# Cross-attention values as two blocks of 512 columns

## What was changed

The values become two blocks, `val0` and `val1`, each of 512 columns. One of their weight units is one k chunk of 512 columns, so a block has eight units, and a matmul moves 512 weight columns. The order of blocks becomes q0, val0, q1, q2, q3, val1; half of `val1` (four units) stands ahead of the second head's transposes and half behind the third's. ScalarE and VectorE copy and split whole banks of 512 columns, with the thresholds of the semaphores to match. What is left out below is the load's source and its two forms, and counts of semaphores.

```diff
                                     "gate2_0", "gate2_1", "gate2_2", "branch2_0", "branch2_1", "branch2_2", "gate2_3", "branch2_3")]
     order += [(f"out{c}", "full") for c in range(4)]
     order += [(f"kv{c}", "full") for c in range(4)]
-    for c in range(4):
-        order += [(f"q{c}", "full"), (f"kv{4 + c}", "full")]
+    order += [("q0", "full"), ("val0", "wide"), ("q1", "full"), ("q2", "full"), ("q3", "full"), ("val1", "wide")]
     order = [(n, "branch" if n.startswith("branch") else kind) for n, kind in order]
     order += [(f"o{c}", "full") for c in range(4)]
     ups, downs = [[(f"up{q}_{c}", "full") for c in range(4)] for q in range(4)], [
...
 UNIT, UNITS = {}, []
 for _name, _kind in BLOCKS:
     UNIT[_name] = len(UNITS)
-    UNITS += [(_name, n) for n in range(4 if _kind == "full" else 1)]
+    UNITS += [(_name, n) for n in range({"full": 4, "wide": 8, "branch": 1}[_kind])]
 NUNIT = len(UNITS)
 RING = 9
 UW = 2 * BW
...
 
 
 def units_of(name):
-    return 1 if name.startswith("branch") else 4
+    return 1 if name.startswith("branch") else 8 if name.startswith("val") else 4
 
 
 def is_last(u):
...
                 s, used = psum_set(name)
                 if used:
                     pe.wait_ge(gemm_free[s], 2 * used)
-                u0, units, kcs = first_unit(name), units_of(name), 2
+                u0, units, kcs = first_unit(name), units_of(name), 1 if kind == "wide" else 2
                 for un in range(units):
                     u = u0 + un
                     w_at = lambda W, k, c, m: W[:, u % RING, k * BW + c:k * BW + c + m]
-                    nt = {"fm": 2, "tm": n // P}[kind]
+                    nt = {"fm": 2, "tm": n // P, "wide": n // P}[kind]
                     first = True
                     for reg in range(nt):
                         for k in range(kcs):
...
                                 o = G[s][reg][:, 0:n]
                                 ops = ((w_at(WHi, k, reg * P, P), hi(kc)), (w_at(WHi, k, reg * P, P), lo(kc)),
                                        (w_at(WLo, k, reg * P, P), hi(kc)))
+                                start = kc == 0
+                                ends = last
+                            elif kind == "wide":
+                                o = G[s][reg][:, :]
+                                tok = slice(reg * P, reg * P + P)
+                                w_hi, w_lo = WHi[:, u % RING, :], WLo[:, u % RING, :]
+                                ops = ((hi(kc)[:, tok], w_hi), (lo(kc)[:, tok], w_hi), (hi(kc)[:, tok], w_lo))
                                 start = kc == 0
                                 ends = last
                             else:
...
 
                 for c in range(4):
                     gemm(f"q{c}", *H, ready=h_ready if c == 0 else None, ready_at=8)
-                    if c < 3:
-                        gemm(f"kv{4 + c}", *mmin, kind="tm", n=MEM)
                     if c == 0:
+                        gemm("val0", *mmin, kind="wide", n=MEM)
                         norm_tokens(1, M[3]).then_inc(ms_done, 1)
                     if c == 2:
                         pe.wait_ge(*of_layer(at["kt_ready"], 8))
...
                 def attn_out(h, k):
                     if k == 0:
                         pe.wait_ge(*of_layer(at["pt_ready"], 2 * h + 2))
-                        pe.wait_ge(*of_layer(at["vm_ready"], (2, 4, 8, 8)[h]))
+                        pe.wait_ge(*of_layer(at["vm_ready"], (2, 2, 4, 4)[h]))
                         if h < 2:
                             pe.wait_ge(*of_layer(at["p_exp"], 12 + 4 * h))
                         if h == 3:
...
                 attn_transposes(0)
                 attn_scores(1)
                 attn_scores(2)
-                block = parts("kv7", *mmin, kind="tm", n=MEM)
-                some(block, 2)
+                block = parts("val1", *mmin, kind="wide", n=MEM)
+                some(block, 4)
                 attn_transposes(1)
                 attn_scores(3)
                 attn_out(0, 0)
...
                     act.wait_ge(*of_layer(at["mmx"], k + 1))
                     do(act.activation(MMhi[:, k, :], MMX[:, k, :], ACT.Copy), at["mm_hi"])
 
-                def kv_copy(c):
+                def keys_copy(c):
                     for b, bank, free in banks(f"kv{c}"):
-                        if c < 4:
-                            do(act.activation(KThi[:, 2 * c + b, :], bank[:, 0:MEM], ACT.Copy), at["kqv_hi"])
-                        else:
-                            do(act.activation(VMhi[:, b, (c - 4) * BW:(c - 3) * BW], bank[:, 0:BW], ACT.Copy), at["kqv_hi"])
+                        do(act.activation(KThi[:, 2 * c + b, :], bank[:, 0:MEM], ACT.Copy), at["kqv_hi"])
+
+                def values_copy(c):
+                    for b, bank, free in banks(f"val{c}"):
+                        do(act.activation(VMhi[:, b, 512 * c:512 * c + 512], bank[:, :], ACT.Copy), at["kqv_hi"])
 
                 squares(1, "norm_xattn")
                 act.wait_ge(*of_layer(at["mm_ready"], 8))
                 for c in range(4):
-                    kv_copy(c)
+                    keys_copy(c)
                 def exponentials(h, ts=range(TT)):
                     if h >= 2:
                         act.wait_ge(*of_layer(at["pt_done"], 2 * (h - 1)))
...
                         exponentials(0)
                     for b, bank, free in banks(f"q{c}"):
                         do(act.activation(Qhi[:, 2 * c + b, :], bank[:, :], ACT.Copy), at["kqv_hi"])
-                    if c < 3:
-                        kv_copy(4 + c)
                     if c == 0:
+                        values_copy(0)
                         factors(1)
 
                 def transposed(h):
...
                 transposed(2)
                 exponentials(3, (2, 3))
                 out_hi(0)
-                kv_copy(7)
+                values_copy(1)
                 out_hi(1)
                 transposed(3)
                 out_hi(2)
...
                     s = psum_set(f"q{c}")[0]
                     for b in range(2):
                         k = 2 * c + b
-                        dve.wait_ge(*of_layer(at["kqv_hi"], QUERIES_AT(c) + b + 1))
+                        dve.wait_ge(*of_layer(at["kqv_hi"], QUERIES_AT[c] + b + 1))
                         stt(Qlo[:, k, :], G[s][b][:, :], 1.0, Qhi[:, k, :].bitcast(F32), ALU.mult, ALU.subtract, at["q_ready"])
                         dve.nop().then_inc(gemm_free[s], 1)
 
                 def values_low(c):
-                    s = psum_set(f"kv{4 + c}")[0]
+                    s = psum_set(f"val{c}")[0]
                     for b in range(2):
-                        cols = slice(c * BW, (c + 1) * BW)
-                        dve.wait_ge(*of_layer(at["kqv_hi"], VALUES_LOW_AT(c) + b + 1))
-                        stt(VMlo[:, b, cols], G[s][b][:, 0:BW], 1.0, VMhi[:, b, cols].bitcast(F32), ALU.mult, ALU.subtract, at["vm_ready"])
+                        cols = slice(c * 512, (c + 1) * 512)
+                        dve.wait_ge(*of_layer(at["kqv_hi"], VALUES_LOW_AT[c] + b + 1))
+                        stt(VMlo[:, b, cols], G[s][b][:, :], 1.0, VMhi[:, b, cols].bitcast(F32), ALU.mult, ALU.subtract, at["vm_ready"])
                         dve.nop().then_inc(gemm_free[s], 1)
 
                 def transposed_low(h):
...
 
                 for c in range(4):
                     keys_low(c)
-                for c in range(3):
-                    queries_low(c)
-                    values_low(c)
+                queries_low(0)
+                values_low(0)
+                queries_low(1)
+                queries_low(2)
                 maxima(0)
                 normalise(0)
                 queries_low(3)
...
                 transposed_low(2)
                 normalise(3)
                 out_lo(0)
-                values_low(3)
+                values_low(1)
                 out_lo(1)
                 transposed_low(3)
                 out_lo(2)
```

More of the change, by code:

```diff
@@ L182 @@
     mlstm_mex_ready=1, mlstm_within=4, s5_xp_zero=2, s5_ct_ready=2, s5_bt_ready=4, s5_sq=2, s5_tanh=2,
-    s5_val_ready=2, mghi_ready=8, attn_mm_hi=8, sq_ready=24, attn_kqv_hi=24, attn_kt_ready=8, attn_q_ready=8, attn_vm_ready=8,
+    s5_val_ready=2, mghi_ready=8, attn_mm_hi=8, sq_ready=24, attn_kqv_hi=20, attn_kt_ready=8, attn_q_ready=8, attn_vm_ready=4,
     attn_p_exp=16, attn_pt_hi=8, attn_pt_ready=8, attn_ohi_ready=8, up_relu=32, up_hi=32, hx_ready=8, h_ready=24, hg_decay_ready=5,
@@ L419, in build @@
         Qhi, Qlo = MG_R, YS_R[:, 16:24, :]
-        QUERIES_AT, VALUES_LOW_AT = (lambda c: 8 + 4 * c), (lambda c: 10 + 4 * c)
+        QUERIES_AT, VALUES_LOW_AT = (8, 12, 14, 16), (10, 18)
         VMhi, VMlo = (YS_R[:, 4 * n:4 * n + 4, :].rearrange("p a b -> p (a b)").rearrange("p (m c) -> p m c", m=2) for n in range(2))
@@ L541, in _ @@
                         src = rows(w_in[L], COL["gates"] + int(name[4]) * D + int(name[6]) * BW)
+                    elif name.startswith("val"):
```

(8 more changed lines are left out.)

## What the kernel has to compute

```python
def cross_attention(h, mem_n, w_q, w_kv, w_o):
    bsz, s, _ = h.shape
    q = (h @ w_q).reshape(bsz, s, XATTN_HEADS, XATTN_HD)      # 4 heads of 256
    k, v = jnp.split(mem_n @ w_kv, 2, axis=-1)
    k = k.reshape(bsz, -1, XATTN_HEADS, XATTN_HD)
    v = v.reshape(bsz, -1, XATTN_HEADS, XATTN_HD)
    scores = jnp.einsum('bshd,bmhd->bhsm', q, k).astype(jnp.float32) * (XATTN_HD ** -0.5)
    p = jax.nn.softmax(scores, axis=-1).astype(v.dtype)
    o = jnp.einsum('bhsm,bmhd->bshd', p, v).reshape(bsz, s, D_MODEL)
    return o @ w_o
```

## Baseline

| what | us |
|---|---|
| median of three runs | 2004.21 |
| the profiled execution, its time | 2003.37 |
| the profiled execution, its span | 2001.6 |
| TensorE busy (PE) | 1972.8 (99%) |
| TensorE on the chain that ended last | 90% of the span |
| ScalarE / VectorE / GpSimd busy | 910.9 / 939.4 / 1066.0 |
| TensorE's waits for others in 500 to 650 us | 1.0 (gemm, for VectorE's work_split) and 0.8 (mix, for VectorE's work) |
| TensorE's two longest waits of the run | 5.5 (for a DMA, at the start) and 2.2 (for VectorE's merged, from 11 to 13.3 us) |

### One profiled run, no edit

One profiled execution on the slowest core, in us unless ns is written; L12 is line 12 of the kernel. 1 busy time (PEld: TensorE's weight loads), 2 busy tenths in 40 slices (PEclk: granted clock), 3 DMA queues, 4 the chain that ended last, 5 costly groups with the idle time before them and its releaser, 6 DMA issues.

```text
span 2001.6 us, 32348 instructions
## 1 busy us (share of the span) xinstructions
PE 1972.8 (99%) x12683; PEld 1646.9 (82%) x12683; DVE 939.4 (47%) x1434; ACT 910.9 (46%) x1563; POOL 1066.0 (53%) x1348
## 2 busy tenths in 40 slices
PE   8999999999999999999999999999999999999998
PEld 7788788878988888888897878888798888888886
DVE  6756888845134321211257578877631532211212
ACT  6744554345445442423356546353554544333323
POOL 4554544845834545546465445467477344645451
PEclk9999999999999999999999999999999999999999
DMA  6322223323422333333333232333344133333322
GB/s 181 111 75 74 80 80 91 99 92 103 142 88 78 98 96 96 99 95 100 96 96 80 70 85 79 81 95 86 101 137 123 58 95 95 100 96 97 99 95 74
DMA packets 200500, 190.82 MB, mean 95 GB/s; under 512 B 23386, under 2 KB 198044, under 8 KB 199964
## 3 DMA queue, kind: packets, MB, share of 16 engines
q1 hardware_dynamic: 200348, 188.76, 32.1%
HBM read 184.51 MB, written 3.15 MB: 94 GB/s over the span
## 4 chain that ended last, share of the span: by engine, by line
PE 90%; DVE 6%; ACT 2%; DMA 1%; issue 1%; SPq 0%; POOL 0%; DVEq 0%; ACTq 0%
PE gemm L626 82%; PE mix L626 7%; DVE work L1707 2%; DVE work L1698 1%; DMA small<-in_s_log_step_dram 1%; DVE work_split L1707 1%; ACT work L1620 0%; DVE s_small L2318 0%; DVE work L1702 0%; DMA w_raw<-in_w_in_dram 0%; ACT w_hi L1234 0%; DVE h_lo L1707 0%; DVE merged L1707 0%; DVE work L1813 0%; DVE work L1704 0%
## 5 line engine op out<-in xcount | busy, mean ns | idle before, releaser
L619 POOL TENSOR_TENSOR w_lo<-w_raw,w_hi 128x256 fp32r<-128x256 f32 x672 | 551.8, 821 | 908.1 <-ACT w_hi L1234 907.7
L626 PE MATMUL gemm<-work_split,w_hi 128*128 128x512 f32 (+1 forms) x2048 | 599.5, 376 | 4.9 <-DVEq L1755 2.8
L626 PE MATMUL gemm<-h_hi,w_hi 128*128 128x512 f32 x1440 | 570.9, 396 | 0.0
L620 POOL TENSOR_TENSOR w_lo<-w_raw,w_hi 128x256 fp32r<-128x256 f32 x672 | 564.1, 839 | 0.0
L626 PE MATMUL gemm<-h_lo,w_hi 128*128 128x512 f32 x1440 | 560.9, 389 | 0.0
L626 PE MATMUL gemm<-h_hi,w_lo 128*128 128x512 f32 x1440 | 560.8, 389 | 0.0
L1234 ACT ACTIVATE w_hi<-w_raw 128x512 fp32r<-128x512 f32 x672 | 382.4, 623 | 229.4 <-DMA w_raw<-in_mlp_w_dram 186.1
L626 PEld LDWEIGHTS gemm<-work_split,w_hi 128*128 128x128 f32 x2048 | 375.5, 188 | 75.8 <-issue 3.2
L626 PE MATMUL gemm<-work_split,w_lo 128*128 128x512 f32 (+1 forms) x1024 | 384.9, 376 | 0.0
L626 PEld LDWEIGHTS gemm<-h_hi,w_hi 128*128 128x128 f32 x1440 | 270.3, 188 | 60.3 <-issue 3.4
L626 PEld LDWEIGHTS gemm<-h_lo,w_hi 128*128 128x128 f32 x1440 | 270.5, 188 | 57.0 <-issue 2.9
(11 more groups left out here) (310 smaller groups left out, 1714.6 us busy)
## 6 DMA issues: line engine op xcount, KB each, us to landing
w_raw<-in_mlp_w_dram SPq DMA_DIRECT2D x256, 256.0 KB, 2.7
w_raw<-in_w_in_dram SPq DMA_DIRECT2D x224, 256.0 KB, 2.7
w_raw<-in_xattn_w_kv_dram SPq DMA_DIRECT2D x64, 256.0 KB, 3.0
w_raw<-in_w_branch_dram SPq DMA_DIRECT2D x32, 256.0 KB, 2.6
w_raw<-in_w_out_dram SPq DMA_DIRECT2D x32, 256.0 KB, 2.7
w_raw<-in_xattn_w_q_dram SPq DMA_DIRECT2D x32, 256.0 KB, 2.7
w_raw<-in_xattn_w_o_dram SPq DMA_DIRECT2D x32, 256.0 KB, 2.7
work<-in_x_dram SPq DMA_DIRECT2D x4, 512.0 KB, 6.4
```

The costliest lines, as they stand in the source:

```text
L619: pool.tensor_tensor(lo[:, 0:half], raw[:, 0:half], hi[:, 0:half].bitcast(F32), ALU.subtract)
L620: pool.tensor_tensor(lo[:, half:], raw[:, half:], hi[:, half:].bitcast(F32), ALU.subtract).then_inc(split_ready, 1)
L626: return pe.matmul(o, w, a, start=start, stop=stop, skip_group_check=True)
```

## Forecast, written ahead of the run

TensorE was taken to set the pace in the cross-attention. 2004.2 us before, plus 2 x (4.7 - 2.9) = 3.6 for wait less gain, plus 3 for the clock, was given as about 2010.5 us, range 2006.0 to 2014.5.

## Measured

The kernel needs nearly the same time, 0.34% more.

The changed kernel takes 2010.82 us (median of 6 runs, 2009.08 to 2012.46), the kernel before 2003.95 us (6 runs, 2003.33 to 2005.16): 6.9 us more, a ratio of 1.0034 with a 95% interval of 1.0024 to 1.0043. The forecast was 2010.5 us.

A forecast was written before the change was run, and what follows sets the result against it.

The forecast's parts named there:

- The late split and its wait: Second value block, behind the last query block: three units split late, TensorE waits about 4.7 us per layer.
- The clock: Behind the 4.7 us wait in each cross-attention: granted clock falls to about 0.54, some 1.5 us more per layer.
- The gain from the shape: Cross-attention value matmuls: 96 of 512 columns replace 192 of 256, 23.0 us become 21.8, 1.2 us saved per layer.
- The gain from covered waits: TensorE's waits at second transposes (0.8 us) and third head's outputs (0.95 us) vanish; with the shape 2.9 us per layer.
- The sum: Whole kernel: 2004.2 us before, plus 3.6 net without the clock, plus 3 for the clock, given as 2010.5 us.
- The way to the other side: At the late units: ScalarE splits earlier, wait only about 2 us, clock holds, about 2002.5 us; no separate chance given.

## Looking back

### Why the prediction was right

The main cause of the 6.9 us: ScalarE's order of work. It makes the high parts of the weights only up to five units past the block that it has reached, and the second value block now has eight units. The last three came only behind the first head's outputs, TensorE stood about 4.5 us in each layer (the profile prints 4.37), and the granted clock then fell to half for some 3.4 us. With those three units split earlier, and nothing else changed, the kernel took 1996.32 us instead of 2010.82 us, and the kernel before 2003.72 us. The loss from the late units, 12.4 us between the two profiled executions and 14.5 us by the medians of two sessions, hid a gain of 7.4 us.

Point by point:

- **The late split and its wait.** Forecast from the kernel before: after TensorE starts the second half of the block, ScalarE begins the late units 4.00 us and GpSimd delivers the first 6.1 us later; TensorE has one unit of 1.4 us, so it waits about 4.7 us. Measured: the profile prints a wait of 4.37 us in both layers; by starts it is 4.5 us, since the half block took 11.76 us and only 5.54 us with the units split early, and 1.7 us of the difference is the clock. The delivery came 5.93 us after the start. The units behind it brought no further wait, as forecast. The kernel before, with the late split put into it alone, took 2014.32 us, 10.6 us more than without.
- **The clock.** Forecast 1.5 us per layer, from the granted clock of 0.54 that followed a 2.2 us wait early in the run. Measured 5.78 - 4.08 = 1.7 us in the first layer and 5.83 - 4.08 = 1.75 us in the second, at a granted clock of 0.50. With two of the three units early, the wait was 1.64 us and the clock stayed at 1.00; in the kernel before it fell once behind a wait of only 1.4 us (last section). So the forecast was right in the clock's fall behind a wait of over 4 us, which came in all four traced places of the cross-attention, but its evidence was thin: behind shorter waits the clock fell at some places and not at others. The Trainium skill, "TensorE: Matmul & The Clock Gate", Part 1, says that the array is granted either 1.2 or 2.4 GHz, by how busy it has been. The stretches that lie wholly on one side agree with 0.50 and 1.00.
- **The gain from the shape.** Forecast 1.2 us per layer: a 256-column matmul takes 119.8 ns, a 512-column one 227.3 ns, so half the columns take more than half the time. Measured: the kernel with the early split took 2.41 us less than the same kernel with its value matmuls in halves, 1.2 us per layer.
- **The gain from covered waits: mis-sized.** The prediction took the two waits of the kernel before at 0.8 and 0.95 us, near the 0.82 and 0.95 us that the timeline prints as idle, 1.8 us per layer, and a gain of 2.9 us with the shape. The early split shows 96.00 - 92.32 = 3.7 us. By starts the waits were longer: the half block before the second head's transposes took 592.35 - 588.50 = 3.85 us for 24 matmuls of 119.8 ns, which is 0.97 us of wait; and from the fourth head's transposes at 605.41 to the third head's outputs at 607.40 went 1.99 us where the early split needs 604.55 - 603.76 = 0.79 us, so 1.20 us. The printed idle begins at a matmul's modelled end, after the next could have started: a row of one 256-column matmul is printed 0.28 us long where starts lie 0.12 us apart. Together the waits make 2.2 us per layer, with the shape 3.4. Of the last 0.3 us, 0.19 us lie in the outputs of the third and fourth head, right behind the second wait (5.78 us before, 5.59 us with the early split), and 0.06 us in the transposes behind the first (0.85 and 0.79 us).
- **The sum.** The forecast's terms, 2004.2 + 3.6 + 3, add up to 2010.8 us; it said 2010.5. Per layer its gain was 0.8 us too low, its wait 0.2 us too high and its clock 0.2 us too low, so the terms as measured give 2 x (4.5 + 1.7 - 3.7) = 5.0 us instead of 6.6. The traces agree: from the first query block to the product behind the heads the changed kernel took 616.17 - 517.64 = 98.53 us in the first layer and 98.57 us in the second, against 96.00 us in both before, 5.1 us in all. The spans of the two profiled executions differ by 5.7 us, of which 0.5 us (517.64 - 517.18) arise before the first cross-attention. The medians differ by 6.9 us: the profiled execution of the changed kernel is its fastest (2009.08 us of 2009.08 to 2012.46). What the slower ones lose is open, for they have no trace. A clock that stays low longer in some executions, as it did in the second layer of the kernel before with the late split, would explain it, but the mean granted clocks on record do not go with the times (0.993 at 2009.16 us, 0.995 at 2011.48 us). So that 2010.5 and 2010.8 us lie so close is in part luck.
- **The way to the other side.** It needed a wait of only 2 us and a clock that holds, and put the time at 2002.5 us. The kernel with two of three units early had just that, a wait of 1.64 us, and took 2000.48 us; the changed kernel itself did not come near it.

### What to carry to other kernels

When a block gets more units, count what each engine's program does ahead of it: a lead of five units that covered a block of four does not cover one of eight, and the missing units come wherever the producer's order next allows, here behind a consumer's results. A change that shows a small loss may hold a larger gain, and one row of the producer's timeline beside the consumer's start shows it. Price a wait by the distance of starts, and add what the clock takes behind it.

### What the runs showed of the hardware

One wait can cost two prices. In the kernel before with one weight unit split late, TensorE waited 4.48 us in both layers, and the low clock behind it cost 1.6 us in one and 2.7 us in the other. The stretches (us, TensorE busy, granted clock, DMA share, GB/s), first layer and second:

```profile
604.00:606.00 2.00, 0.11 (x1) 1.00 0.00 0
606.00:608.00 2.00, 2.00 (x10) 0.52 0.00 0
608.00:610.00 2.00, 2.00 (x9) 0.63 0.06 16
...
1592.00:1593.00 1.00, 0.00 (x0) 0.76 0.00 0
...
1596.00:1598.00 2.00, 2.00 (x8) 0.50 0.09 26
1598.00:1600.00 2.00, 2.00 (x8) 0.67 0.30 106
```

In the first layer the clock fell when TensorE was at work again and came back during 608 to 610; in the second it fell while TensorE still stood and came back only during 1598 to 1600, about 1599.3 (0.67 over two us is half speed for 1.3 of them), 5.8 us after work began at 1593.54. The Trainium skill, "TensorE: Matmul & The Clock Gate", Part 1, says that the number of slow matmuls at a kernel's start varies from run to run. Here it varied between two layers of one execution.

The length of a wait alone does not tell whether the clock falls. A wait of 1.64 us left it whole in both layers of the kernel with one of eight units late. A wait of 2.2 us early in the run of the kernel before, from 11 to 13.3 us, was followed by a granted clock of 0.54 from 14 to 16 us. And a printed wait of 1.4 us near 29 us (for VectorE's work), which the kernel before and the one with all units split early both have, was followed by half the clock in the first and by a whole one in the second. The stretches, in that order:

```profile
32.00:34.00 2.00, 2.00 (x12) 0.50 0.67 113
```

```profile
32.00:34.00 2.00, 2.00 (x17) 1.00 0.56 151
```

What decides it is not shown here.
